# Query-major value products, token-major attention gates, pooling moved among the gates, and two pairs of score banks in a sparse-attention block

### Which function is being tuned?

```python
def branch_inputs(x, norm_gain, w_in, q_gain, k_gain):
    h = rmsnorm(x, norm_gain)
    z = h @ w_in            # 1024 -> q 1024, k 256, v 256, ag 1024, pu 1024, pg 1024, ma 1024, mp 1024
    ...
def sink_attention(q, k, v, bias, sinks, mask):   # windows of 64 + 128 keys, 16 heads of 64, 4 key heads
    logits = jnp.einsum('...qgrd,...kgd->...grqk', qg, k).astype(jnp.float32) * (HEAD_DIM ** -0.5)
    logits = logits + bias.reshape(N_KV_HEADS, GROUP_REP, Q, K)
    ...
    p = jnp.exp(logits - m)
    denom = jnp.sum(p, axis=-1, keepdims=True) + jnp.exp(s - m)
    out = jnp.einsum('...grqk,...kgd->...qgrd', (p / denom).astype(v.dtype), v)
def pool_branch(u, hist, start, pool_w, pool_scale):   # running means over 2, 4, 8, 16 tokens, by group
    ...
    mixed = jnp.einsum('bngc,gcd->bngd', mixed.reshape(B, N, N_POOL_GROUPS, POOL_GROUP), pool_w)
    return mixed.reshape(B, N, POOL_WIDTH) * pool_scale
def merge(x, attn_o, ag, pool_o, pg, ma, mp, w_attn_br, w_pool_br, w_out):
    a = (attn_o * jax.nn.silu(ag)) @ w_attn_br
    p = (pool_o * jax.nn.silu(pg)) @ w_pool_br
    return x + (jax.nn.sigmoid(ma) * a + jax.nn.sigmoid(mp) * p) @ w_out
```

### Which lines change?

- `pv` is transposed: the probabilities are the stationary operand and the values, with a column of ones beside them, the moving one. An item is 16 matmuls of 65 columns (8 head rows by 2 key tiles) with queries on the partitions; column 64 is the denominator. The sink is added on VectorE, which then takes a reciprocal and does eight products of 128x64 into the gates. The sink matmuls, the denominator matmuls and ScalarE's Ln and Exp of `norm` are gone.
- The gates `ag` are formed token-major (tokens stationary, 512 weight columns moving): 34 groups of 8 matmuls instead of 40 of 416 columns. A half of them holds four weight blocks for 17 tiles.
- The gated output is turned back to channel-major by four transposes per item (`tr`), one item later, copied out by ScalarE.
- Both score steps of the next item stand together, and alternate between banks 0, 1 and banks 4, 5. The dense steps beside attention have banks 6 and 7.
- All of the pooling moves ahead of attention, with the `ag` gates among it; the two samples are one item (34 items).
- Beside the first 15 items now stand the merge gates of four column blocks and the late values. The early merge gates use Tanh instead of Exp, Ln and Exp.

```diff
-NG_GATES = 3
+GATES_BESIDE = {3: 3, 2: 2, 1: 1, 0: 0.8}
+AHEAD = 4
...
-    gates = [("ag", i, c) for i in range(8) for c in range(NCH)]
-    n_pool = NG_GATES * NCH * 3
+
+    gates = [(h, t) for h in range(2) for t in range(NT + 1)]
     n_taken = 0
-    for kind, a in pool_parts(0, NG_GATES * NCH):
-        if pool_step(kind, a, lambda: bk.rot(0, 8)):
+
+    def agates(upto):
+        nonlocal n_taken
+        while n_taken < min(upto, len(gates)):
+            h, t = gates[n_taken]
+            step("ag", h, t, banks=[bk.rot(0, 8)], blocks=[("ag", 4 * h + k, 0) for k in range(4)])
             n_taken += 1
-            while gates and (40 - len(gates)) * n_pool < n_taken * 40:
-                gate(*gates.pop(0))
-    for g in gates:
-        gate(*g)
-
-
-    items = [(t, 0, kb) for t in range(NT) for kb in range(2)]
-    for n in range(4):
-        items.insert(2 * EARLY_TILES + 2 + 5 * n, (NT, n // 2, n % 2))
-    n_first = 2 * EARLY_TILES
+
+    due = 0.0
+    for kind, a in pool_parts():
+        pool_step(kind, a)
+        if kind == "pu":
+            due += GATES_BESIDE[a[1]] / 2
+            agates(int(due))
+    agates(len(gates))
+    step("early")
...
+    items = [(t, kb) for t in range(NT) for kb in range(2)]
+    for n in range(2):
+        items.insert(2 * EARLY_TILES + 4 + 9 * n, (NT, n))
+    n_first = 2 * EARLY_TILES + 1
...
-        return bk.rot(4, 4)
+        return bk.rot(6, 2)
...
+    ahead = [p for jb in range(AHEAD) for p in gates_of(jb)]
+    late = list(LATE_VALUES)
+    for n, p in enumerate(ahead):
+        first.append(p)
+        if late and (n + 1) * len(LATE_VALUES) >= (len(LATE_VALUES) - len(late) + 1) * len(ahead):
+            first.append(("v", (late.pop(0),)))
+    later = []
+    for jb in range(8):
+        later += branches_of(jb)
+        if jb + AHEAD < 8:
+            later += gates_of(jb + AHEAD)
+    later += [("fin", a) for a in fins[:FINS_EARLY]]
...
+    pairs = [[(0, bk.n[0]), (1, bk.n[1])], [(4, bk.n[4]), (5, bk.n[5])]]
+
+    n_sc = 0
+
+    def scores(item, kt):
+        nonlocal n_sc
+        if item[0] == 0 and kt == 0:
+            return
+        n_sc += 1
+        step("sc", *item, kt, banks=pairs[n_sc % 2])
...
+        fill_at(2 * n + 1)
         if n + 1 < len(items):
             scores(items[n + 1], 0)
-        fill_at(2 * n + 1)
-        if n + 1 < len(items):
             scores(items[n + 1], 1)
+        if n:
+            turned(items[n - 1])
...
+                elif kind == "ag":
+                    h, t = a
+                    b, u = banks[0]
+                    e.wait_ge(filled[b], u)
+                    e.activation(out=ga[0:rows(t), t, h * 512:(h + 1) * 512], in_=pb[b][0:rows(t), :], func=AF.Silu).then_inc(emptied[b], 1)
...
-                elif kind == "norm":
-                    t, sq, kb = a
-                    q0, nq = item_shape(t, sq)
-                    b, u = banks[1]
-                    n_n += 1
+                    e.activation(out=praw[0:nk, n % 2, :, 0:W], in_=pb_sc[banks[0][0] // 4][0:nk, :, 0:W], func=AF.Exp, scale=0.125).then_inc(sc_gone, 1)
+                elif kind == "tr":
+                    t, kb = a
+                    b, u = banks[0]
                     e.wait_ge(filled[b], u)
-                    if n_n > 2:
-                        e.wait_ge(ain, n_n - 2)
-                    ds = dsb[:, n_n % 2, 0:4 * nq]
-                    e.activation(out=ds, in_=pb[b][:, 0:4 * nq], func=AF.Ln).then_inc(emptied[b], 1)
-                    e.wait_ge(emptied[b], u)
-                    e.activation(out=ds, in_=ds, func=AF.Exp, scale=-1.0).then_inc(rd_done, 1)
+                    e.activation(out=aT[:, kb * 4:(kb + 1) * 4, tile_cols(t)], in_=pb[b][:, :].bitcast(BF16)[:, 0:512].rearrange("p (r q) -> p r q", r=4)[:, :, 0:rows(t)], func=AF.Copy).then_inc(emptied[b], 1)
...
-                    e.activation(out=z1, in_=z1, func=AF.Ln, bias=1.0).then_inc(ln_done, 1)
-                    if jb >= 2:
-                        e.wait_ge(*gone(("br1", jb - 2, EARLY - 1, 1)))
-                    e.wait_ge(ln_done, jb + 1)
-                    e.activation(out=th1[:, jb % 2, :, :], in_=z1, func=AF.Exp, scale=-1.0).then_inc(th_done, 1)
...
-                    e.activation(out=z1[:, 2 * c + w, :], in_=pb[b][:, 0:CH], func=AF.Exp, scale=-1.0).then_inc(emptied[b], 1)
+                    e.activation(out=th1[:, jb % AHEAD, 2 * c + w, :], in_=pb[b][:, 0:CH], func=AF.Tanh, scale=0.5).then_inc(emptied[b], 1)
...
+                    for b, u in banks:
+                        e.wait_ge(filled[b], u)
+                    e.tensor_tensor(out=den[0:m, i, 0, :].rearrange("p (f r) -> p f r", f=2), in0=pb23[0:m, :, :, 64],
+                                    in1=es_t[0:m, kb * 8:(kb + 1) * 8].rearrange("p (f r) -> p f r", f=2), op=ALU.add).then_inc(den_done, 1)
+                    e.wait_ge(den_done, n_n)
+                    e.reciprocal(out=den[0:m, i, 1, :], in_=den[0:m, i, 0, :]).then_inc(rd_done, 1)
                     e.wait_ge(rd_done, n_n)
-                    e.tensor_tensor(out=ds, in0=pb[b][:, 0:4 * nq], in1=ds, op=ALU.mult).then_inc(emptied[b], 1)
-                    e.wait_ge(emptied[b], u)
-                    if n_n == 1:
-                        e.wait_ge(*gone(("gate", "ag", 7, NCH - 1)))
-                    gs = ga[:, kb * 4:(kb + 1) * 4, q0:q0 + nq]
-                    e.tensor_tensor(out=gs, in0=ds.rearrange("p (r q) -> p r q", r=4), in1=gs, op=ALU.mult).then_inc(ain, 1)
+                    for hf in range(2):
+                        b, u = banks[hf]
+                        for r in range(4):
+                            gs = ga[0:m, t, kb * 512 + r * 128 + hf * 64:kb * 512 + r * 128 + hf * 64 + 64]
+                            ins = e.scalar_tensor_tensor(out=gs, in0=pb23[0:m, hf, r, 0:64], scalar=den[0:m, i, 1, hf * 4 + r:hf * 4 + r + 1], in1=gs, op0=ALU.mult, op1=ALU.mult)
+                        ins.then_inc(emptied[b], 1)
...
-                    e.tensor_tensor(out=tt[:, n_m % 2, w, :], in0=pb[b][:, 0:CH], in1=th1[:, jb % 2, 2 * c + w, :], op=ALU.mult).then_inc(emptied[b], 1)
+                    e.scalar_tensor_tensor(out=tt[:, n_m % 2, w, :], in0=th1[:, jb % AHEAD, 2 * c + w, :], scalar=1.0, in1=pb[b][:, 0:CH], op0=ALU.add, op1=ALU.mult).then_inc(emptied[b], 1)
...
+                elif kind == "ag":
+                    h, t = a
+                    b, u = banks[0]
+                    weights(blocks)
+                    if u > 1:
+                        e.wait_ge(emptied[b], u - 1)
+                    for kc in range(8):
+                        wg = ring[:, number[blocks[kc // 2]] % RING, (kc % 2) * 512:(kc % 2 + 1) * 512]
+                        ins = e.matmul(pb[b][0:rows(t), :], lhsT=hT[:, kc, tile_cols(t)], rhs=wg, start=(kc == 0), stop=(kc == 7))
...
+                    if n > 2:
+                        e.wait_ge(sc_gone, n - 2)
...
+                    m = rows(t)
+                    for i in range(len(score_tiles(t, kb, kt, 0))):
+                        for hf in range(2):
+                            kk = score_tiles(t, kb, kt, hf)[i]
+                            nk = score_shape(t, kt)[0]
+                            ins = e.matmul(pb[banks[hf][0]][0:nk, i * 4 * m:(i + 1) * 4 * m].rearrange("p (r q) -> p r q", r=4), lhsT=kk,
+                                           rhs=qm[hf * 64:(hf + 1) * 64, kb * 4:(kb + 1) * 4, tile_cols(t)], start=True, stop=True)
...
-                        e.matmul(pb[bd][hf * 64:(hf + 1) * 64, 0:W].rearrange("p (r q) -> p r q", r=4), lhsT=ones_bf[:, :],
-                                 rhs=esr[:, kb, hf, :].unsqueeze(2).to_broadcast([128, 4, nq]), start=True, stop=False)
-                    kts = [kt for kt in range(2) if a + (kt,) in n_score]
-                    for kt in kts:
-                        n = n_score[a + (kt,)]
-                        e.wait_ge(pt_full, n)
-                        first, last = kt == kts[0], kt == kts[-1]
-                        nk = key_tile(t, sq, kb, kt, 0)[2]
-                        for hf in range(2):
-                            kk, v_, nk = key_tile(t, sq, kb, kt, hf)
-                            ins = e.matmul(pb[bo][hf * 64:(hf + 1) * 64, 0:W], lhsT=v_, rhs=pt[0:nk, n % 4, hf, 0:W], start=first, stop=last)
-                        if last:
-                            ins.then_inc(filled[bo], 1)
-                        for hf in range(2):
-                            ins = e.matmul(pb[bd][hf * 64:(hf + 1) * 64, 0:W], lhsT=ones_bf[0:nk, :], rhs=pt[0:nk, n % 4, hf, 0:W], start=False, stop=last)
-                        if last:
-                            ins.then_inc(filled[bd], 1)
+                        for r in range(4):
+                            for kt, n, i in parts:
+                                nk = score_shape(t, kt)[0]
+                                c0 = (i * 4 + r) * m
```

(140 more changed lines are left out.)

249 lines of the change are left out of this document (110 added, 139 removed).

### What did one profiled run look like?

The page is one execution under the profiler, slowest core; times in us unless marked ns, Lnnn a source line. Parts: engine busy times, 40 slices in busy tenths (PEclk is TensorE's granted clock), DMA queues, the critical chain, the costliest instruction groups (busy, mean ns, idle before and its releaser), DMA issues.

```text
span 701.9 us, 12264 instructions; the slowest of 8 cores (696.9 to 701.9 us)
## 1 busy us (share of the span) xinstructions
PE 655.3 (93%) x3868; PEld 344.5 (49%) x3868; DVE 295.5 (42%) x466; ACT 336.5 (48%) x596; POOL 172.4 (25%) x235
## 2 busy tenths in 40 slices
PE   3898899899999899988879999999999999999998
PEld 1554454355555455543334444444455555555554
DVE  3476643400013354448985545455632222222243
ACT  4577879833333233358777877766511111111100
POOL 4000020000037865320011222222313232333300
PEclk9999999899999999999999999999999999999999
DMA  8999894222311323130026344534489867554463
GB/s 196 235 249 102 144 183 61 31 29 33 45 17 16 46 31 46 21 55 1 1 31 132 50 72 61 78 53 68 60 163 200 192 140 147 111 118 67 69 178 147
DMA packets 36559, 64.62 MB, mean 92 GB/s; under 512 B 3697, under 2 KB 18225, under 8 KB 36498
## 3 DMA queue, kind: packets, MB, share of 16 engines
q0 software_dynamic: 17840, 31.79, 31.4%
q1 hardware_dynamic: 18656, 32.05, 17.1%
q10 hardware_dynamic: 2, 0.00, 0.0%
HBM read 83.44 MB, written 12.64 MB: 137 GB/s over the span
## 4 chain that ended last, share of the span: by engine, by line
PE 71%; ACT 9%; issue 7%; DMA 5%; POOL 5%; DVE 3%; ACTq 0%; SPq 0%; DVEq 0%; POOLq 0%
PE psum L998 60%; DMA ring<-wts 4%; PE psum L1075 2%; ACT arena L762 2%; PE psum L1105 2%; PE psum L1109 2%; ACT ga L706 2%; ACT ga L731 1%; POOL arena L666 1%; PE psum L1095 1%; DMA gp<-x 1%; PE psum L1052 1%; POOL arena L670 1%; PE psum L1127 1%; POOL arena L674 1%
## 5 line engine op out<-in xcount | busy, mean ns | idle before, releaser
L998 PE MATMUL psum<-hT,ring 128*128 128x416 bf16 x2000 | 376.3, 342 | 4.2 <-DVE hT L843 2.1
L998 PEld LDWEIGHTS psum<-hT,ring 128*128 128x128 bf16 x2000 | 193.0, 98 | 166.4 <-issue 21.6
L617 POOL DMA_DIRECT2D ring<-wts x118 | 64.4, 548 | 284.1 <-PE psum L998 260.5
L821 ACT ACTIVATE arena<-psum 128x416 bf16<-128x416 f32 x48 | 24.8, 518 | 122.3 <-PE psum L998 122.3
L966 DVE SCALAR_TENSOR_TENSOR arena<-arena,psum 128x416 f32<-128x416 bf16 x48 | 28.2, 588 | 109.4 <-PE psum L998 109.4
L762 ACT ACTIVATE arena<-psum 128x1024 bf16<-128x1024 f32 (+1 forms) x70 | 65.4, 934 | 15.7 <-PE psum L1075 15.2
L896 DVE TENSOR_TENSOR arena<-arena 128x1024 bf16<-128x1024 bf16 (+1 forms) x70 | 45.3, 649 | 49.2 <-ACT arena L762 37.6
L998 PE MATMUL psum<-ga,ring 128*128 128x416 bf16 x320 | 62.9, 339 | 1.2 <-DMA ring<-wts 1.2
L998 PE MATMUL psum<-gp,ring 128*128 128x416 bf16 x320 | 62.9, 339 | 0.0
L998 PE MATMUL psum<-qm,ring 128*128 128x416 bf16 x320 | 58.4, 339 | 0.0
L924 DVE TENSOR_TENSOR arena<-arena 128x860 f32<-128x860 f32 (+1 forms) x20 | 21.4, 1071 | 76.4 <-ACT arena L786 70.0
(11 more groups left out here) (84 smaller groups left out, 625.0 us busy)
## 6 DMA issues: line engine op xcount, KB each, us to landing
ring<-wts POOLq DMA_DIRECT2D x118, 256.0 KB, 4.5
gp<-x SPq DMA_DIRECT2D x16, 512.0 KB, 18.6
yT<-arena SPq DMA_DIRECT2D x28, 208.0 KB, 2.2
arena<-xT SPq DMA_DIRECT2D x6, 832.0 KB, 6.3
scr<-ga SPq DMA_DIRECT2D x1, 3072.0 KB, 33.5
arena<-scr SPq DMA_DIRECT2D x4, 512.0 KB, 6.4
pw_sb<-xT SPq DMA_DIRECT2D x6, 208.0 KB, 4.4
xrx<-xT SPq DMA_DIRECT2D x6, 208.0 KB, 5.4
```

Source lines behind the costliest of these rows:

```text
L617: e.dma_start(out=ring[:, i % RING, :], in_=wts[STORED.index((typ, j))]).then_inc(w_in[i % RING], 16)
L821: e.activation(out=th[:, n_m % 2, w, :], in_=pb[b][:, 0:CH], func=AF.Tanh, scale=0.5).then_inc(emptied[b], 1)
L998: ins = e.matmul(pb[b][:, 0:CH], lhsT=wb[:, kc, :], rhs=src[:, kc, cols(c)], start=(kc == 0), stop=(kc == 7))
```

### How long did it take before?

| what | value |
| --- | --- |
| time, median of 3 | 704.33 us |
| profiled execution, span of its slowest core | 701.9 us (cores: 696.9 to 701.9) |
| PE busy | 655.3 us (93%), 3868 matmuls |
| ACT, DVE, POOL busy | 336.5 us, 295.5 us, 172.4 us |
| dense matmuls of 416 columns from `hT` (L998) | 2000, 376.3 us busy |
| chain that ended last | PE 71%, ACT 9%, issue 7%, DMA 5%, POOL 5%, DVE 3% |
| 300 to 340 us: PE, DVE, ACT busy | 34.4, 28.4, 28.3 of 40 us |
| 340 to 380 us: PE, DVE, ACT busy | 34.4, 33.7, 29.6 of 40 us |
| 380 to 420 us: PE, DVE, ACT busy | 38.9, 18.9, 30.4 of 40 us |
| 420 to 460 us: PE, DVE, ACT busy | 40.0, 20.5, 31.4 of 40 us |
| weight loads of the 128-column transposes (L1025), mean | 107 ns |

### Did it help?

New time over old: 1.0581, so slower.

The changed kernel took 745.2 us (median of 4 runs, 742.92 to 746.12) against 704.56 us before (4 runs): a ratio of 1.0581, interval 1.0558 to 1.0604, so 41 us slower. The forecast was 698 us, 689 to 711. A time is the median of all executions of a kernel; the ratios leave out one slow execution each of three experiments (738.67, 745.1 and 850.06 us), without which those medians would be lower by 0.4 us at most.

What follows compares the result with a forecast made beforehand. TensorE was taken to bound the kernel; the terms -13 + 5 - 1 - 3 - 1.5 + 2.5 - 1 + 4 + 2 were summed to -6 us, so about 698 us, range 689 to 711.

Steps and rivals of the forecast that it cites:

- Weights held in the ring: Four gate blocks held for 17 tiles leave few free slots at the change of halves and start of attention: +4 us.
- The chain through VectorE: Beside the first 15 items VectorE's 3.6 us per item nears TensorE's 3.8; with dense steps, +5 us of new waits.
- The wait for the exponential: At an item's second score step, TensorE's 13.3 us wait for banks nearly all goes with two pairs: -13 us.
- the 0.1 us per item: Four score matmuls together save one change to and from 64 rows per item, about 0.1 us each: -3 us.
- The pooling's last chain: At the end of pooling, the last chain drains with little beside it: +2 us.
- The attention gates: Gate products: 272 matmuls of 512 columns at about 0.23 us against 320 at 0.19: +2.5 us.
- The small matmuls: Value product and transposes back: 60 ns per small matmul, 1.18 us per item against 1.21, -1 us over all items.
- The rival by which they go at 0.1 us: Small matmuls take a weight load's 0.1 us, not 0.06: 544 cost 22 us more, about 719 us; chance of slower 0.22.

Runs made afterwards that it cites:

- the kernel with both edits: Changed kernel with second-half gate blocks in their own buffer, late value tiles early, and next item's scores behind value product and normalisation: 704.08 us, ratio 1.0013.

### Why was the prediction wrong?

The change made the kernel 41 us slower (745.2 against 704.6 us), where a gain of 6 was forecast. The main cause is new waits of TensorE, of two kinds, and a clock that falls behind them: with both kinds of wait taken out and the arithmetic unchanged, the kernel took 704.1 us.

**Weights held in the ring (forecast +4 us, measured 23).** The forecast saw that four gate blocks, held for 17 tiles, would leave the ring of eight slots for weight blocks short at the change of halves and at the start of attention, but took each as a short pause. All four loads of the second half could be issued only after the last tile of the first half, and TensorE stood 7.9 us there, then 5.5 us at the start of attention. A third wait of 5.8 us, for slots that the two value blocks held through the first 15 items, was missed. With the second half's blocks in a buffer of their own and the value tiles early, the time fell from 745.2 to 721.9 us; with the buffer alone to 730.3.

**The chain through VectorE (forecast +5 us; measured 27.8 us of waits for VectorE in the items, 19 us of time by order alone).** This is the step whose reasoning failed; the ring's term was of the right kind, but mis-sized and without its third wait. The forecast compared VectorE's work in an item, 3.6 us, with TensorE's 3.8 and concluded that TensorE would rarely wait. The work was sized well (the trace shows two products of 0.69, 0.16, 0.20 and 1.63 us and the gaps between them), but the wait comes from the order. The normalisation (the reciprocal of the denominators and eight products of 128x64) stood behind the next item's bias products, which wait for that item's exponentials; there was one pair of output banks, so the next value product, and the transposes, waited for it. From score steps to the end of the normalisation it was 5.5 us, while TensorE had by estimate about 3.3 us of work to do meanwhile beside the first 15 items. With the score steps moved behind the value product and its normalisation, and nothing else, the time fell to 726.6 us; with the normalisation cut from eight products to two and the order kept, to 723.7 us.

**The clock (no term in the forecast).** The average granted clock of the profiled core fell from 0.993 to 0.967, as a share of the upper of its two levels, 2.4 and 1.2 GHz. TensorE ran at 1.00 with no idle time from 260 to 328 us, then idled 1.6 us or more in each stretch of 4 us up to 344 us, and was granted 0.77, 0.81, 0.62 and 0.53 in the four stretches from 332 us on. The Trainium skill, "TensorE: Matmul & The Clock Gate", section "HAM oscillation — how this bites in real kernels", describes this: waits for data between bursts of matmuls throttle the array, and the next burst starts slow. By that rule removing the waits gives the clock back without touching a matmul, and the traces agree: with both kinds of wait repaired the clock is 0.990 to 0.995, and the busy time of the same 4136 matmuls is 644.9 instead of 657.4 us. Of the 40.6 us between these two profiled executions 28.1 are idle time, and the 12.5 of busy time are put down to the clock. The sum of the waits does not decide it: with one pair of score banks and everything else repaired, TensorE idled 84.5 us, half of it in 32 waits of 1.3 us or less, at a clock of 0.986 to 0.991, where the changed kernel idled 87.2 us at 0.967 to 0.977.

**What was right.** The wait for the exponential, 13.3 us, did go. With everything else repaired (704.1 us), giving the scores one pair of banks again cost 35 us, though in an order that has no work between the two score steps. The four score matmuls of an item start within 0.54 us, where two pairs took 0.64: the 0.1 us per item was right. The pooling's last chain, forecast at 2 us, left a wait of 3.7 us. The attention gates now go in 34 groups that start every 1.72 us instead of 40 every 1.41, 2 us more; the forecast said 2.5, though its own two prices (272 at 0.23, 320 at 0.19 us) give 1.8.

**The small matmuls were over-priced.** The forecast took 60 ns for a 65-column product with a new stationary operand, from transposes of 128 columns at 55 ns, and a gain of 1 us in all. Sixteen of them started within 0.48 us, 30 ns each; with the four transposes (0.23 us) an item costs 0.71 us where the products before cost 1.21, by estimate about 15 us less over the 30 full items. The rival by which they go at 0.1 us, and the time to 719 us (its 22 us on 698 make 720), is refuted for full tiles. TensorE's busy time with the waits repaired is 10.4 us lower than before (644.9 against 655.3), and it is idle 12.5 us longer (59.1 against 46.6): the 13.3 us for the exponential are gone, but about 20 us of smaller waits for VectorE within the items came in. That is why the change, even with both causes removed, ends level at 704.1 us.

### What carries over to other kernels?

A weight block's price in a ring is the time that it is held: when a step needs several blocks at once for a long loop, follow the slot that each next load reuses to its last user, and lay the next group's loads ahead of that. When two engines' work in an item is nearly equal, comparing the sums is not enough; write down each engine's order and follow the chain from issue to the freeing of the buffer, since a step behind another's wait inherits that wait. A saving on the bounding engine is worth little if the change adds idle time to it: here 10.4 us less work met 12.5 us more idle time with both causes removed, and with them in place the clock fell as well.

### What did the runs show of the hardware?

The loads of stationary operands with 128 columns and with 32 columns, and the 65-column products on them, changed kernel (count, busy us, mean ns, idle before):

```profile
L1134 PEld LDWEIGHTS psum<-arena 128*128 128x128 bf16 x496 | 18.4, 100 | 4.4 <-issue 4.1
...
L1134 PEld LDWEIGHTS psum<-arena 128*32 128x32 bf16 x32 | 1.8, 94 | 0.8
...
L1134 PEld LDWEIGHTS psum<-arena 32*32 32x32 bf16 x16 | 1.4, 88 | 0.9
```

And the value product of the sample item and the score step after it, TensorE's timeline of the kernel with both edits:

```profile
469.26 2.41 PE L1146 MATMUL psum<-arena 128*32 128x65 bf16 x24
471.60 0.61 PE L1118 MATMUL psum<-qm,arena 64*128 64x512 bf16 x4
```

With 128 stationary columns the products started every 30 ns (16 in 0.48 us); with 32 columns, a quarter of the weights, every 98 ns (24 in 2.34 us). The products on the smaller operand come three times slower. The Trainium skill, "TensorE: Matmul & The Clock Gate", section "Weight-path perf modes — Fast Weight Load (FWL) and DoubleRow", says that the fast load is on when the number of weights is 128 and the type is not FP32. The trace agrees with it: busy time per load is 37 ns at 128 columns (18.4 us over 496) and 56 and 88 ns at 32. Here it touches two items, so it costs by estimate only about 3 us (48 products at 68 ns more); in a kernel with many narrow tiles padding them to 128 columns would be the thing to try, which was not done here.
